# Expert tiles of a mixture-of-experts block: seats loaded once and passed along by VectorE

## What was changed

A seat record is now loaded once, into the last two columns of a four-deep ring of (number, weight) pairs in SBUF, three tiles ahead. Once a tile VectorE copies the ring's last three pairs to `moved` and from there to its first three, and copies the number of the pair for the next gather to `gidx` and that of the tile being stored to `sidx`; the weight is read from `moved`. Copies of numbers go by value, so the table holds them as floats, and the copy to an index turns them into integers. GpSimd's loop is: wait for VectorE's passing-on, gather, load two seat transfers, wait for `ysb`, scatter. It has no wait on a transfer any more, and loads two seat transfers a tile in place of six. VectorE waits for the seat transfer and, as before, for the previous scatter. Ahead of the loop, the table's filler rows are made as integers by GpSimd and turned into floats by VectorE (one memset, one copy); the numbers in `prs` get one more small copy too.

```diff
-        gid, sid, wcol = at(203, 2), at(203.25, 2), at(203.5, 2)
-        padt = at(72, P, 4)
+        ring, moved = at(203, 8), at(203.25, 6)
+        gidx, sidx = at(203.5, 2).bitcast(U32), at(203.75, 2).bitcast(U32)
+        padt, padi = at(72, P, 4), at(203, P, 2).bitcast(I32)
...
-            seats = padt.bitcast(I32)
-            pool.memset(seats, 0).then_inc(pool_self, 1)
-            pool.wait_ge(pool_self, 2)
-            spare = seats.rearrange("p (r s) c -> p r s c", s=TT)
             for h in range(2):
-                pool.iota(spare[:, :, :, 2 * h], [[0, P // TT], [2, TT]], base=2 * SEQ + h, channel_multiplier=0).then_inc(pool_self, 1)
-            pool.wait_ge(pool_self, 4)
-            pool.dma_start(seat_dram.rearrange("(p a) c -> p (a c)", p=P), padt.rearrange("p a c -> p (a c)")).then_inc(dm_tab, 16)
+                pool.iota(padi.rearrange("p (r s) c -> p r s c", s=TT)[:, :, :, h], [[0, P // TT], [2, TT]],
+                          base=2 * SEQ + h, channel_multiplier=0).then_inc(ints_ready, 1)
             for d, (a, b, base, step) in ((0, (0, 9, 0, 1)), (0, (9, 17, 7, -1)), (1, (0, 9, 8, -1)), (1, (9, 17, 0, 1))):
                 pool.iota(kxi[:, d, a:b], [[step, b - a]], base=base, channel_multiplier=0).then_inc(ints_ready, 1)
             pool.iota(n8i, [[CH, NCH]], base=0, channel_multiplier=0).then_inc(ints_ready, 1)
             pool.iota(quarter, [[0, 1]], base=1 << 30, channel_multiplier=0).then_inc(ints_ready, 1)
-            pool.wait_ge(ints_ready, 6)
+            pool.wait_ge(ints_ready, 8)
+            pool.wait_ge(pad_ready, 1)
+            pool.dma_start(seat_dram.rearrange("(p a) c -> p (a c)", p=P), padt.rearrange("p a c -> p (a c)")).then_inc(dm_tab, 16)
...
-            def load_seats(dst, row, done):
+            def load_seats(row):
 
                 for h in range(2):
-                    g.dma_start(dst[TT * h:TT * h + TT], seat_dram[row, 2 * h:2 * h + 2]).then_inc(done, 16)
-
-            def load_weight(row):
-                for h in range(2):
-                    g.dma_start(wcol[TT * h:TT * h + TT], seat_dram[row, 0:2]).then_inc(dm_wcol, 16)
+                    g.dma_start(ring[TT * h:TT * h + TT, 6:8], seat_dram[row, 2 * h:2 * h + 2]).then_inc(dm_seat, 16)
 
             def load_x():
-                g.indirect_dma_start(xg, None, h2_half, bass.IndirectOffsetOnAxis(ap=gid[:, 0:1].bitcast(U32), axis=0)).then_inc(dm_xg, 16)
+                g.indirect_dma_start(xg, None, h2_half, bass.IndirectOffsetOnAxis(ap=gidx[:, 0:1], axis=0)).then_inc(dm_xg, 16)
 
             def row_of(n):
                 return pool.value_load(rowtab[:, n], min_val=0, max_val=NE * CAP - TT)
-            load_seats(gid, slice(0, TT), dm_gid)
-            load_seats(sid, slice(0, TT), dm_sid)
-            load_weight(slice(0, TT))
+            load_seats(slice(0, TT))
             pool.wait_ge(dm_h2, 16 * CH)
             pool.wait_ge(dm_pad, 16)
-            pool.wait_ge(dm_gid, 32)
+            pool.wait_ge(S4["shifted"], 2)
             load_x()
             pool.wait_ge(S3["route_end"], 1)
-            pool.wait_ge(dm_xg, 16)
-            load_seats(gid, bass.ds(row_of(slice(1, 2)), TT), dm_gid)
-            pool.wait_ge(dm_gid, 64)
-            pool.wait_ge(S4["xt_job"], 1)
+            load_seats(bass.ds(row_of(slice(1, 2)), TT))
+            pool.wait_ge(S4["shifted"], 4)
             load_x()
-            pool.wait_ge(dm_xg, 32)
-            load_seats(gid, bass.ds(row_of(slice(2, 3)), TT), dm_gid)
+            load_seats(bass.ds(row_of(slice(2, 3)), TT))
             pool.wait_ge(dm_res, 16 * CH)
             with pool.Fori(0, NE) as e:
                 a = pool.value_load(meta[:, bass.ds(e, 1)], min_val=0, max_val=MAXT)
                 b = pool.value_load(meta[:, bass.ds(e + 1, 1)], min_val=1, max_val=MAXT)
                 with pool.Fori(a, b) as n:
-                    pool.wait_ge(dm_gid, 32 * n + 96)
-                    alone(pool)
-                    pool.wait_ge(S4["xt_job"], n + 2)
+                    row = row_of(bass.ds(n + 3, 1))
+                    pool.wait_ge(S4["shifted"], 2 * n + 6)
                     alone(pool)
                     load_x()
-                    pool.wait_ge(dm_sid, 32 * n + 32)
+                    load_seats(bass.ds(row, TT))
+                    pool.wait_ge(S4["y_evac"], 2 * n + 3)
                     alone(pool)
-                    pool.wait_ge(S4["y_evac"], 1 + n + 1)
-                    alone(pool)
-                    g.indirect_dma_start(x3_half, bass.IndirectOffsetOnAxis(ap=sid[:, 0:1].bitcast(U32), axis=0), ysb, None,
+                    g.indirect_dma_start(x3_half, bass.IndirectOffsetOnAxis(ap=sidx[:, 0:1], axis=0), ysb, None,
                                          compute_op=ALU.add).then_inc(dm_y, 16)
-                    row = row_of(bass.ds(n + 1, 1))
-                    load_weight(bass.ds(row, TT))
-                    row3 = row_of(bass.ds(n + 3, 1))
-                    pool.wait_ge(dm_xg, 16 * n + 48)
-                    alone(pool)
-                    load_seats(gid, bass.ds(row3, TT), dm_gid)
-                    pool.wait_ge(dm_y, 16 * n + 32)
-                    alone(pool)
-                    load_seats(sid, bass.ds(row, TT), dm_sid)
             last = pool.value_load(meta[:, NE:NE + 1], min_val=1, max_val=MAXT)
-            pool.wait_ge(dm_gid, 32 * last + 96)
-            pool.wait_ge(dm_sid, 32 * last + 32)
-            pool.wait_ge(dm_wcol, 32 * last + 32)
+            pool.wait_ge(dm_seat, 32 * last + 96)
...
+            nc.vector.memset(padt, 0.0).then_inc(pad_zero, 1)
+            dve.wait_ge(ints_ready, 2)
+            dve.wait_ge(pad_zero, 1)
+            nc.vector.tensor_copy(padt[:, :, 0::2], padi).then_inc(pad_ready, 1)
...
+            me.did(v.memset(ring[:, 0:6], 0.0))
+            me.did(v.tensor_copy(prs[:, :, :, 0::2], prsi))
...
+            def shift():
+
+                v.tensor_copy(moved, ring[:, 2:8]).then_inc(S4["seat_read"], 1)
+
+            def spread():
+
+                v.tensor_copy(gidx[:, 0:1], moved[:, 4:5]).then_inc(S4["shifted"], 1)
+                v.tensor_copy(ring[:, 0:6], moved).then_inc(S4["shifted"], 1)
+            dve.wait_ge(dm_seat, 32)
+            shift()
+            dve.wait_ge(S4["seat_read"], 1)
+            spread()
             dve.wait_ge(S4["xt_job"], 1)
             take_x()
+            dve.wait_ge(S4["shifted"], 2)
+            dve.wait_ge(dm_seat, 64)
+            shift()
+            dve.wait_ge(S4["seat_read"], 2)
+            spread()
 
             for n in ("hid_ready", "y_evac"):
                 dve.sem_inc(S4[n], 1)
@@ -1289,12 +1292,19 @@
                         v.tensor_copy(hT[:, c], banks[3 + c][:, 0:2 * TT]).then_inc(S4["hT_ready"], 1)
                     dve.wait_ge(S4["xt_job"], n + 2)
                     take_x()
-                    dve.wait_ge(dm_wcol, 32 * n + 32)
+                    dve.wait_ge(dm_seat, 32 * n + 96)
                     alone(dve)
+                    dve.wait_ge(S4["shifted"], 2 * n + 4)
+                    alone(dve)
+                    dve.wait_ge(S4["y_evac"], 2 * n + 1)
+                    shift()
+                    dve.wait_ge(S4["seat_read"], n + 3)
+                    spread()
                     dve.wait_ge(dm_y, 16 * n + 16)
                     alone(dve)
+                    v.tensor_copy(sidx[:, 0:1], moved[:, 0:1]).then_inc(S4["y_evac"], 1)
                     dve.wait_ge(S4["y_job"], n + 1)
-                    v.scalar_tensor_tensor(ysb, banks[5][:], wcol[:, 1:2], ga2h, ALU.mult, ALU.mult).then_inc(S4["y_evac"], 1)
+                    v.scalar_tensor_tensor(ysb, banks[5][:], moved[:, 1:2], ga2h, ALU.mult, ALU.mult).then_inc(S4["y_evac"], 1)
...
-                        pe.wait_ge(S4["y_evac"], 1 + n)
+                        pe.wait_ge(S4["y_evac"], 1 + 2 * n)
```

More of the change, by code:

```diff
@@ L175, in program @@
         iota4, ebase, pcol, onesw = R1(0, 4), R1(1, 16), R1(2, 1), R1(3, 16)
+        prsi = R1(28, CH, 2, 2).bitcast(I32)
         ebi, pci = R1(4, 16).bitcast(I32), R1(5, 1).bitcast(I32)
@@ L319, in program @@
         dm_xt = [sem(f"dm_xt{i}") for i in range(2)]
+        pad_zero, pad_ready = sems("pad_zero", "pad_ready")
         dm_scat, dm_tab, dm_res, dm_h2, dm_ga2, dm_pad = sems("dm_scat", "dm_tab", "dm_res", "dm_h2", "dm_ga2", "dm_pad")
-        names4 = ("h1_job", "h3_job", "sl_ready", "hid_ready", "ht_job", "hT_ready", "y_job", "y_evac", "xt_job", "xt_evac")
+        names4 = ("h1_job", "h3_job", "sl_ready", "hid_ready", "ht_job", "hT_ready", "y_job", "y_evac", "xt_job", "xt_evac",
+                  "seat_read", "shifted")
         S4 = {n: sem(n) for n in names4}
         dm_w = [sem(f"dm_w{i}") for i in range(2)]
-        dm_xg, dm_y, dm_gf, dm_gid, dm_sid, dm_wcol = sems("dm_xg", "dm_y", "dm_gf", "dm_gid", "dm_sid", "dm_wcol")
+        dm_xg, dm_y, dm_gf, dm_seat = sems("dm_xg", "dm_y", "dm_gf", "dm_seat")
         dm_fin = [sem(f"dm_fin{i}") for i in range(CH)]
@@ L520, in _ @@
```

(12 more changed lines are left out.)

## What the kernel has to compute

```python
def hier_moe(h, w_group, b_group, w_router, b_router, w1, w3, w2):
    ...
    expert_id = g_idx * EXPERTS_PER_GROUP + e_idx          # top-1 group, top-2 experts in it
    gates = jnp.einsum('tk,tke->te', weights, jax.nn.one_hot(expert_id, N_EXPERTS, dtype=F32)).astype(h.dtype)
    out = jnp.zeros_like(t)
    for e in range(N_EXPERTS):                              # 16 experts, 1024 -> 512 -> 1024
        hid = jax.nn.silu(t @ w1[e]) * (t @ w3[e])
        out = out + gates[:, e:e + 1] * (hid @ w2[e])
    return out.reshape(shp)
...
x = x + ga2 * hier_moe(hm, ...)
return rmsnorm(x, final_g)
```

## Baseline

| | |
|---|---|
| median of 3 runs | 1213.81 us (1210.21 to 1215.9) |
| profiled execution | 1211.71 us, its span 1210.1 us |
| PE busy | 1040.3 us (86%), mean granted clock 0.937 |
| DVE / ACT / POOL busy | 545.1 / 345.2 / 329.7 us |
| DMA queue of SyncE's transfers (q1) | 175.66 MB, 41.9% of 16 engines |
| DMA queue of GpSimd's transfers (q0) | 28.76 MB, 11.2% of 16 engines |
| chain that ended last | PE 55%, DMA 22%, DVE 11%, issue 5% |

### Its profile

One profiled execution on the slowest core, in us unless ns is written; L12 is line 12 of the kernel. 1 busy time (PEld: TensorE's weight loads), 2 busy tenths in 40 slices (PEclk: granted clock), 3 DMA queues, 4 the chain that ended last, 5 costly groups with the idle time before them and its releaser, 6 DMA issues.

```text
span 1210.1 us, 19760 instructions
## 1 busy us (share of the span) xinstructions
PE 1040.3 (86%) x7030; PEld 622.2 (51%) x7031; DVE 545.1 (45%) x1146; ACT 345.2 (29%) x483; POOL 329.7 (27%) x442
## 2 busy tenths in 40 slices
PE   6899999957999779999973899899999999698890
PEld 1454444324767564455542566566565655466550
DVE  5646886958999962454452121121212121121124
ACT  3616654655444412123220111111111111111113
POOL 3000011221312200010103354454454544334441
PEclk9999999988999879999985999999999999899995
DMA  9722356521232239122135668857727277988837
GB/s 358 281 75 70 106 172 191 156 45 34 63 79 51 43 87 341 53 105 105 65 126 181 216 189 284 286 184 241 243 48 247 47 249 243 339 264 294 288 72 286
DMA packets 109877, 205.94 MB, mean 170 GB/s; under 512 B 15161, under 2 KB 44489, under 8 KB 109457
## 3 DMA queue, kind: packets, MB, share of 16 engines
q1 hardware_dynamic: 87280, 175.66, 41.9%
q0 software_dynamic: 19984, 28.76, 11.2%
q10 hardware_dynamic: 2576, 1.07, 0.5%
HBM read 171.58 MB, written 27.05 MB: 164 GB/s over the span
## 4 chain that ended last, share of the span: by engine, by line
PE 55%; DMA 22%; DVE 11%; issue 5%; ACT 3%; POOLq 1%; POOL 1%; SPq 0%; DVEq 0%; ACTq 0%
DMA block_output<-arena 8%; PE bank L1636 8%; DMA arena<-normed_tokens,arena 8%; PE bank L1553 6%; PE bank L1384 6%; PE bank L1376 6%; PE bank L1609 4%; PE bank L1618 4%; PE bank L1356 3%; PE bank L1414 3%; PE bank L1444 3%; DMA arena<-expert_seats 2%; PE bank L1508 2%; PE bank L1321 2%; DMA arena<-w 2%
## 5 line engine op out<-in xcount | busy, mean ns | idle before, releaser
L839 ACT ACT_TABLE_LOAD x40 | 51.3, 1283 | 465.1 <-PE bank L1609 465.1
L1609 PE MATMUL bank<-arena 128*64 128x256 f32 x1280 | 148.6, 386 | 12.8 <-DMA arena<-w 11.4
L1636 PE MATMUL bank<-arena 128*64 128x512 f32 x640 | 158.9, 642 | 0.0
L1618 PE MATMUL bank<-arena 128*64 128x128 f32 x2560 | 146.5, 273 | 0.0
L1618 PEld LDWEIGHTS bank<-arena 128*64 128x64 f32 x2560 | 142.5, 137 | 5.8
L1286 DVE TENSOR_TENSOR arena<-arena,bank 128x128 f32<-128x128 f32 x80 | 23.0, 287 | 252.8 <-ACT arena L839 200.1
L1609 PEld LDWEIGHTS bank<-arena 128*64 128x64 f32 x1280 | 93.2, 140 | 78.3 <-issue 37.1
L571 POOL DMA_DIRECT2D arena<-expert_seats x168 | 87.4, 521 | 157.2 <-DMA block_output<-arena 81.3
L1553 PE MATMUL bank<-arena 128*128 128x512 f32 x256 | 113.3, 596 | 1.5 <-DVE arena L1163 1.5
L1636 PEld LDWEIGHTS bank<-arena 128*64 128x64 f32 x640 | 45.5, 147 | 85.6 <-issue 85.6
L611 POOL DMA_INDIRECT block_output<-arena x40 | 65.4, 1634 | 71.7 <-DVE arena L1297 45.8
(11 more groups left out here) (287 smaller groups left out, 1450.7 us busy)
## 6 DMA issues: line engine op xcount, KB each, us to landing
arena<-w SPq DMA_DIRECT2D x48, 2048.0 KB, 16.0
arena<-w_mod SPq DMA_DIRECT2D x16, 1024.0 KB
arena<-w_mod SPq DMA_DIRECT2D x4, 2048.0 KB, 10.2
arena<-arena SPq DMA_DIRECT2D x16, 288.0 KB, 3.8
arena<-x SPq DMA_DIRECT2D x2, 2048.0 KB, 15.6
arena<-w_in SPq DMA_DIRECT2D x2, 2048.0 KB, 21.1
arena<-w_out SPq DMA_DIRECT2D x4, 1024.0 KB, 13.8
arena<-x SPq DMA_DIRECT2D x8, 512.0 KB, 4.6
```

Source lines behind the costliest of these rows:

```text
L839: A(sl, banks[0][:, 0:2 * HC], ACT.Silu).then_inc(S4["sl_ready"], 1)
L1609: mm = nc.tensor.matmul(banks[0][TT * g:TT * g + TT, 0:2 * HC], x_block(k), ew1[s_][:, k, 2 * HC * g:2 * HC * g + 2 * HC], start=(k == 0), ...
L1618: mm = nc.tensor.matmul(banks[1 + c][TT * g:TT * g + TT, 0:HC], x_block(k), ew3[s_][:, k, f0:f0 + HC], start=(k == 0), stop=(k == KD - 1))
L1636: mm = nc.tensor.matmul(banks[5][TT * h:TT * h + TT, :], hT[:, c, TT * g:TT * g + TT], ew2[s_][:, 2 * g + c, 512 * h:512 * h + 512], start ...
```

## On the chip

The kernel now needs 3.8% less time.

The changed kernel takes 1167.8 us (median of 4 runs, 1166.96 to 1168.39) against 1214.62 us before in the same comparison: a ratio of 0.9623, 95% interval 0.9603 to 0.9643. The profiled spans are 1165.4 us and 1210.1 us.

The account below looks back on a forecast made before the run. It took TensorE, waiting for gathered rows, to bound the expert loop; about 60 us freed less 6, 6 and 2 us given back left 46 us off 1214.62 us, so 1168 us, 8 times in 10 between 1155 and 1188.

Parts of the forecast that it names:

- The cause: Expert loop: TensorE waits for gathers that GpSimd issues only behind scatter (8.71 us) and seat loads, 7.5 us after the transposes.
- A gather that starts 3 us after the transposes: GpSimd's loop: with VectorE's evacuation and three small copies ahead of it, the gather starts an estimated 3 us behind the transposes.
- TensorE's stops for gathers, 34 us, go: Expert loop: 34 us of TensorE standing still for gathers (43.0 less 9.1 ahead of the loop) would go.
- The 6 us held back for gathers still late under weight traffic: Expert loop: 6 us given back from the gain for gathers that still land late under weight traffic.
- the 8.7 us used for such a gather: Expert loop: assumed gather time where weights stream, 6.4 us otherwise, so it lands after 9.4 to 11.7 us.
- The slower matmuls behind such stops, 31 us, of which 26 go: Expert loop: the remaining about 31 us taken for slower matmuls behind stops, going but for about 5 us.
- 39 steps: Expert loop: 40 tiles make 39 steps, 519.1 us in all, of which 441.9 us if all were undisturbed.
- Weights: 6 us of new waits: Expert loop: 6 us given back for new waits for weights where an expert has two tiles.
- Preparation ahead of the loop, 2 us lost: Ahead of the expert loop: 2 us given back for the preparation.
- 46 us: Whole kernel: net gain, about 60 us freed less 6, 6 and 2 us given back.
- The way to slower: Expert loop: late seats make every gather miss its tile; loop 30 us longer, 1244 us in all; chance of slower 0.04.

## Looking back

### Why the prediction was right

The prediction was 1168 us for a kernel that took 1214.6 us before and 1167.8 us after. Its mechanism held in the main; its sum came out through terms that were off in both directions, and that it met the measured time within 1 us is luck.

**The cause.** It said that TensorE bounds the expert loop and stands still only for gathered rows, because GpSimd issued each gather behind the landing of a scatter and behind the transfers of seats (the token numbers and weights of a tile) that followed it. That is the main cause: TensorE's stops for gathers inside the loop (time in which it stands still for gathered rows) fell from 33.9 us to none, and what the loop took beyond its stops and its undisturbed tiles, mostly slower matmuls behind stops, from 20.5 to 4.5 us. The runs show it. With a bare wait for the scatter put back at the end of each tile the changed kernel took 1197.7 us (ratio to before 0.9864); with two seat transfers issued behind that wait as well, and awaited by the next scatter, 1221.08 us (1.0064), the whole gain and more. With the four transfers that were saved put back into the changed kernel, but behind no such wait, it took 1170.54 us (0.9649). A second chain was in it too: with GpSimd waiting in each tile for the landed gather, then loading two seat transfers, and the next gather waiting for these, it took 1180.86 us (0.9745), a third of the gain.

**What it missed in that cause.** It named the scatter and the seat loads, and not the loads of GpSimd's registers. A wait for the scatter need not cost anything: moved from the end of the tile to behind the loads of GpSimd's registers, with all else equal, it left the changed kernel at 1169.79 us (0.9633), against 1197.7 us. What decides is the whole row of things between one scatter and the transposes that use the next gather, against two tiles of 11.34 us. From the transposes, in us:

| | scatter starts | scatter | on to the gather's start | on to its transposes | sum |
|---|---|---|---|---|---|
| kernel before, 848.41 to 873.81 | 5.92 | 8.71 | 4.20 | 6.57 | 25.40 |
| wait and two seat transfers, 718.64 to 744.50 | 5.92 | 8.84 | 4.52 | 6.58 | 25.86 |
| bare wait at the end of the tile, 803.44 to 828.14 | 5.93 | 8.92 | 3.34 | 6.51 | 24.70 |
| bare wait behind the register loads, 795.16 to 817.83 | 5.94 | 8.78 | 0.97 | 6.98 | 22.67 |

Two tiles are 22.67 us. The first three sums exceed that by 2.73, 3.19 and 2.03 us, and TensorE's stops in those tiles were 2.57, 3.03 and 1.87 us. In the last one the transposes came on time: the gather started 15.69 us after the first ones, and with 6.4 us, what gathers beside weights took in the kernel before, it landed after about 22.1 us (an estimate), 0.6 us early. After the change the scatter is not in the row at all: the gather starts 2.8 us after the transposes. All 16 gathers that stopped TensorE inside the loop before were in flight together with an expert's weights. Without weights the row is short: from the transposes at 886.71 the scatter started after 5.92 us and took 5.01, the gather went 2.68 us later and took 3.41, 17.0 us in all. The Trainium skill, page "DMA: Bandwidth & Descriptors", section "Anatomy of one DMA — SWDGE (gpsimd) path", says that DMA engines do not wait on semaphores, the issuing sequencer does; the trace agrees, since GpSimd sat 8.07 us for a scatter in front of the gather that needed nothing from it. The same page, section "Rules for kernel authors", says to issue a transfer early and to wait for it late; the trace agrees, since the same wait cost about 29 us at the end of the tile and nothing clear of the noise behind the register loads.

**A gather that starts 3 us after the transposes.** Measured 2.8 us (814.76 to 817.56), with 0.68 us of evacuation and three copies of 0.15 to 0.16 us. Right.

**TensorE's stops for gathers, 34 us, go.** They went, all 33.9 us. One of the 16, of 2.90 us, had no scatter ahead of it: it ended at 670.10 us, and its gather had waited until 663.12 us for seats that were loaded only behind the gather before (656.67 us). The 6 us held back for gathers still late under weight traffic were not needed: the 8.7 us used for such a gather was the time of a scatter. Gathers of the kernel before took 6.3 to 6.8 us well inside a stretch of weights, and 7.6 to 8.8 us only in four cases, issued from 0.2 us ahead to 1.1 us behind the start of an expert's weights (the longest at 686.30 us, the weights at 685.96). In the kernel after the gather goes ahead of them (736.35 us, the weights at 738.04), and none came late.

**The slower matmuls behind such stops, 31 us, of which 26 go.** This term was mis-sized. The prediction counted 39 steps (from one tile's transposes to the next's); the loop has 40, as the 164 transposes in fours show 41 groups. That leaves 20.5 us, not 31, for slower matmuls before, and 4.5 us after: 16 us went, not 26. They came with the stops, but not with each: behind 9 of the 16 the second product took 4.6 to 5.35 us and not 3.65, which cost 1.7 to 2.1 us each and 17 us together; behind the other 7, of 0.22 to 2.90 us, it took 3.65 us. What decides between the two is open. Two stretches of the kernel before (PE, PEld, DVE, ACT, POOL busy, then granted clock, DMA share, GB/s), the second with a stop of 2.82 us in it that ended at 835.35, and one of the kernel after:

```profile
802.00:813.00 11.00, 11.00 (x120) 7.45 (x118) 2.47 (x6) 1.67 (x2) 6.92 (x9) 1.00 0.29 48
830.00:841.00 11.00, 8.18 (x64) 4.30 (x62) 1.71 (x5) 0.57 (x2) 5.55 (x8) 0.84 0.62 208
```

```profile
802.00:813.00 11.00, 11.00 (x118) 7.22 (x114) 2.70 (x10) 1.67 (x2) 3.83 (x4) 1.00 1.04 353
```

A clock of 1.00 is 2.4 GHz throughout; 0.84 is a stretch spent partly at 1.2 GHz, and the 16 matmuls of the second product took 5.35 us there and 3.65 us in the undisturbed tiles. The transfers are not what slows them: the last stretch moved 353 GB/s at a clock of 1.00. In the kernel after, the stretch from 800 to 900 us ran at 1.00 without a stop, where before it was 0.97. The Trainium skill, page "TensorE: Matmul & The Clock Gate", section "Part 1: The HAM clock gate (the "warmup" mystery)", says that the throttled state is the default and activity releases it; the trace agrees so far as each of the 9 slow products stands behind a stop of 1.8 to 2.9 us, but 7 stops had none behind them.

**Weights: 6 us of new waits.** Measured 6.9 us (11.4 to 18.3): four new waits of 1.33 to 1.41 us and the old one longer by 1.4 us. For one expert the three transfers were issued from 715.37 to 716.47 us, and the last took 22.36 us and landed at 738.83 us, 23.5 us after the first was issued. TensorE was through with the two tiles between (22.7 us) at 737.84 and stood still for 1.36 us.

**Preparation ahead of the loop, 2 us lost.** Instead the first transposes came 1.6 us earlier. The last rank matmuls of the routing, before any seat is loaded, already stood 1.4 us earlier (640.25 to 638.83); where that comes from was not traced.

Together: 46 us, less 10 for the slower matmuls and 1 for weights, plus 6 for late gathers and 3.6 for the preparation, is 44.6 us, and the spans differ by 44.7 us. The number was met because these errors cancel.

**The way to slower.** Seats queued behind the gather could have landed late and been passed on late by VectorE, with every gather late for it. VectorE's wait for seats ahead of its first copy was 4.1 us in total, one time, ahead of the loop. It did not happen.

### What to carry to other kernels

Where one engine issues several streams of transfers in order, add up everything in its program between two issues: the wait, the transfer, the register loads and the issues behind the wait; compare the sum with the time that the loop gives it (two tiles here), since a sum just above costs its excess and, behind over half of the stops here, slower matmuls, and one just below costs nothing. Take the transfer times from where other traffic is heaviest: without weights the same row was 17.0 us against 22.7 us for two tiles. Before building rings and hand-overs, try the cheap edit: put the wait as late in the program as its own need allows, behind register loads and behind issues that do not depend on it. It was tried here only on the changed kernel; what it gives in the kernel before is not shown. Count the steps of a loop from the number of instructions, not from the number of tiles, and expect the next stream (here the weights) to take back part of the gain.

### What the runs showed of the hardware

- Loads into GpSimd's registers and the passing of waits are not small beside a tile of 11.3 us: 1.8 us between the landed scatter and the gather inside an expert, 3.3 us where an expert's two bounds are loaded too, both in the kernel with the bare wait. With the loads ahead of the wait it was 0.97 us.
- The adding scatter of the kernel before took 8.4 to 9.4 us when it was issued as an expert's weight transfers began, 5.2 to 7.5 us in the tile after and 4.7 to 5.0 us with no weights in flight. In the kernel after it took 8.2 to 8.3 us in the tile after, which came sooner.
- The gather of the same size took 3.2 to 3.5 us with no weights in flight and 6.3 to 6.8 us well inside a stretch of weights, both in the kernel before.
- A stop of TensorE of less than 3 us can be followed by slower matmuls: 2.82 us of idle time, then 5.35 us for a product that takes 3.65 us. It need not be: the longest stop in the loop, 2.90 us to 670.10 us, had none behind it, and 9 of 16 had.
